# A hybrid attention decoder layer: scores issued one iteration sooner and behind the transposes, maxima first on VectorE, exponentials first on ScalarE

## The edit

TensorE makes the scores of unit v in iteration v (units 0 and 1 both in iteration 1), where it made those of unit v-1, and does so behind the transposes of unit v-2 and not ahead of them. VectorE takes the maxima of unit v-1 ahead of the outputs of unit v-4. ScalarE makes the exponential of unit v-1 ahead of the evacuation of the transposes of unit v-2. Buffers, banks, loads and all instructions stay as they were.

```diff
+def scores_at(v):
+
+    return [0, 1] if v == 1 else [v] if 1 < v < len(UNITS) else []
 ...
             filler(0, 0)
             for v in range(ITERATIONS):
-                if 0 <= v - 1 < n_units:
-                    score(v - 1)
                 if 0 <= v - 2 < n_units:
                     transpose_probs(v - 2)
+                for u in scores_at(v):
+                    score(u)
                 if v:
                     filler(v, 0)
 ...
+                if 0 <= v - 1 < n_units:
+                    unit_exp(v - 1)
                 if 0 <= v - 2 < n_units:
                     unit_pt(v - 2)
-                if 0 <= v - 1 < n_units:
-                    unit_exp(v - 1)
 ...
             for v in range(ITERATIONS):
+                if 0 <= v - 1 < n_units:
+                    unit_max(v - 1)
                 for u in outs_at(v):
                     unit_out(u)
-                if 0 <= v - 1 < n_units:
-                    unit_max(v - 1)
```

## What the kernel has to compute

```python
h = jnp.einsum('bsd,de->bse', x, w_in[l]) + b_in[l]
qa, ka, va, qb, kb, vb, qc, z = jnp.split(h, split_idx, axis=-1)
oa, _ = banded_causal_attention(rope(qa), rope(ka), va, SWA_WINDOW - 1, attn_sinks[l])
ob = dilated_attention(rope(qb), rope(kb), vb)      # pairs (128,1), (512,4), (2048,16)
mk, mv = jnp.split(jnp.einsum('bmd,de->bme', mem, w_mem[l]), 2, axis=-1)
oc = memory_attention(qc, mk, mv)
# each attention: p = exp(s - max(s)); o = (p / sum(p)) @ v, s = q @ k.T * HEAD_DIM**-0.5
y = jnp.concatenate([rms_normalize(oa), rms_normalize(ob), rms_normalize(oc)], axis=-1)
y = y * g_branch[l] * jax.nn.silu(z)
y = jnp.einsum('bse,ed->bsd', y, w_out[l])
x = layer_norm(DEEPNORM_ALPHA * x + y, ln_gain[l], ln_bias[l])
```

## The kernel as it stood

| | value |
|---|---|
| median time | 501.43 us |
| the profiled execution | 500.67 us, its span 498.5 us, granted clock 0.996 |
| TensorE matmul (PE) busy | 488.8 us (98%) |
| weight loads (PEld) busy | 448.3 us (90%) |
| VectorE (DVE) busy | 311.0 us (62%) |
| ScalarE (ACT) busy | 226.6 us (45%) |
| GpSimd (POOL) busy | 70.8 us (14%) |
| PE busy in 226 to 280 us | 54.00 of 54.00 us |
| PE busy in 340 to 400 us | 59.56 of 60.00 us |

### One profiled run, no edit

The page is one execution under the profiler, slowest core; times in us unless marked ns, Lnnn a source line. Parts: engine busy times, 40 slices in busy tenths (PEclk is TensorE's granted clock), DMA queues, the critical chain, the costliest instruction groups (busy, mean ns, idle before and its releaser), DMA issues.

```text
span 498.5 us, 9771 instructions
## 1 busy us (share of the span) xinstructions
PE 488.8 (98%) x3526; PEld 448.3 (90%) x3526; DVE 311.0 (62%) x893; ACT 226.6 (45%) x511; POOL 70.8 (14%) x52
## 2 busy tenths in 40 slices
PE   8999999999999999999999999999999999999994
PEld 7999999999999988888888888899888898888883
DVE  4878644557565853434534468876767868877734
ACT  5632222112211134564545659947374656454540
POOL 0000000000000000111101100023232323231414
PEclk9999999999999999999999999999999999999998
DMA  7984453547632344532331258723333424232022
GB/s 283 376 255 127 159 180 104 193 134 248 212 126 87 105 125 131 158 99 75 95 97 50 98 164 266 233 58 104 114 101 106 135 68 151 67 116 83 1 85 84
DMA packets 51838, 67.97 MB, mean 136 GB/s; under 512 B 9552, under 2 KB 41296, under 8 KB 51792
## 3 DMA queue, kind: packets, MB, share of 16 engines
q1 hardware_dynamic: 51216, 66.31, 41.6%
q10 hardware_dynamic: 576, 1.05, 0.6%
HBM read 51.31 MB, written 16.02 MB: 135 GB/s over the span
## 4 chain that ended last, share of the span: by engine, by line
PE 90%; DVE 3%; ACT 3%; DMA 1%; issue 1%; SPq 0%; DVEq 0%; ACTq 0%
PE long_ps L1032 16%; PE o_ps L979 10%; PE wide L846 8%; PE wide L845 8%; PE wide L844 8%; PE narrow L961 5%; PE long_ps L921 5%; PE long_ps L923 5%; PE long_ps L922 5%; PE wide L949 4%; PE wide L950 3%; PE wide L855 2%; PE wide L857 2%; PE wide L856 2%; DMA x_raw<-in_x_t 1%; PE narrow L1008 1%
## 5 line engine op out<-in xcount | busy, mean ns | idle before, releaser
L846 PE MATMUL wide<-x_hi,w_lo 128*128 128x256 f32 x320 | 89.6, 280 | 0.0
L844 PE MATMUL wide<-x_hi,w_hi 128*128 128x256 f32 x320 | 89.3, 279 | 0.0
L845 PE MATMUL wide<-x_lo,w_hi 128*128 128x256 f32 x320 | 89.3, 279 | 0.0
L845 PEld LDWEIGHTS wide<-x_lo,w_hi 128*128 128x128 f32 x320 | 60.2, 188 | 0.0
L846 PEld LDWEIGHTS wide<-x_hi,w_lo 128*128 128x128 f32 x320 | 60.1, 188 | 0.0
L1113 ACT ACTIVATE spill<-turn 128x512 fp32r<-128x512 f32 x21 | 13.3, 632 | 102.7 <-DVE turn L1349 76.6
L844 PEld LDWEIGHTS wide<-x_hi,w_hi 128*128 128x128 f32 x320 | 59.8, 187 | 0.0
L1622 POOL TENSOR_TENSOR g_lo<-g_raw,g_hi 128x1024 fp32r<-128x1024 f32 x6 | 14.3, 2387 | 268.5 <-ACT g_hi L1118 268.5
L1032 PE MATMUL long_ps<-wo_hi,y_hi 128*128 128x512 f32 (+1 forms) x128 | 52.2, 408 | 0.0
L1032 PE MATMUL long_ps<-wo_lo,y_hi 128*128 128x512 f32 (+1 forms) x128 | 51.4, 402 | 0.0
L1032 PE MATMUL long_ps<-wo_hi,y_lo 128*128 128x512 f32 (+1 forms) x128 | 50.8, 397 | 0.0
(11 more groups left out here) (189 smaller groups left out, 1234.4 us busy)
## 6 DMA issues: line engine op xcount, KB each, us to landing
q_spill<-spill SPq DMA_DIRECT2D x32, 256.0 KB, 2.5
q_pair<-q_spill SPq DMA_DIRECT2D x128, 64.0 KB, 2.0
w_raw<-in_w_qkv SPq DMA_DIRECT2D x12, 512.0 KB, 5.0
x_raw<-in_x_t SPq DMA_DIRECT2D x16, 256.0 KB, 8.0
g_raw<-in_w_gate SPq DMA_DIRECT2D x8, 512.0 KB, 4.1
q_pair<-q_spill SPq DMA_DIRECT2D x32, 128.0 KB, 2.8
q_pair<-q_spill SPq DMA_DIRECT2D x128, 32.0 KB, 1.8
wo_raw<-in_w_out SPq DMA_DIRECT2D x8, 512.0 KB, 4.7
```

The costliest lines, as they stand in the source:

```text
L844: pe.matmul(dst, w_hi[s][:, k, f], t_hi[:, k, cols], start=(k == 0), stop=False)
L845: pe.matmul(dst, w_hi[s][:, k, f], t_lo[:, k, cols], start=False, stop=False)
L846: mm = pe.matmul(dst, w_lo[s][:, k, f], t_hi[:, k, cols], start=False, stop=(k == KT - 1))
```

## Expected

TensorE's nearly gapless matmul stream was taken to bound the attention stage: 501.43 - 7.0 (fewer type changes) - 3.5 (waits for the exponential) = about 491 us. Predicted 491.0 us, 8 in 10 between 488.5 and 495.5.

## Measured

The edit hardly moved the run time (+0.5%).

The change made the kernel slower: 503.3 us (median of 20 runs, 500.27 to 505.59) against 500.89 us before (median of 20, 499.9 to 501.81), ratio 1.005 with a 95% interval of 1.0036 to 1.0064. The forecast was 491.0 us. The profiled execution took 500.27 us and is the fastest of the 20: its granted clock (the mean share of its full clock that TensorE was given) was 0.997, where others went down to 0.989. One more execution had 0.997 and took 500.82 us.

The account below looks back on a forecast made before the run.

Parts of the forecast that it names:

- The queries, the bank ring and the probability buffers give the earlier scores no wait that the transposes did not already have: Attention stage: scores made an iteration sooner meet no new wait for operands, banks or buffers; no cost was counted.
- One change from f32 to fp32r matmuls less in 79 iterations, at 0.088 us each, 7.0 us: TensorE in attention: scores behind transposes leave one costly f32-to-fp32r change per iteration instead of two, in iterations 2 to 80; 7.0 us.
- extra step: TensorE, filler behind transposes: first filler matmul holds the next back 0.32 us, the second only 0.23 us; 0.09 us more.
- Waits of the transposes for the exponential, of which nearly all should go, 3.5 us: TensorE before the transposes: of 5.0 us waiting in 12 places, earlier scores, maxima and exponentials save 3.5 us.
- The way to the other side that was named: VectorE normalises behind maxima, output bank frees later: 0.15 us in 79 iterations, 12 us, ending at 503 us; slower 0.05.

## Review

### Why the prediction was wrong

The forecast was 491 us, faster; the kernel took 503.3 us, slower. **The main cause of the outcome is that the loads of the queries came late.** The change makes the scores an iteration sooner, but left the loads of their operands where they were. With these loads issued sooner and everything else of the change kept, the kernel took 498.0 us, faster than the 501.0 us before: late queries cost 5.3 us, and this is what turned a gain of 3.0 us into a loss.

The traces say how. In two executions at a granted clock of 0.997, of the changed kernel (500.27 us) and of the one with timely queries (497.25 us), the steps from the transposes to the scores behind them add up to 5.2 and 2.2 us. These 3.0 us of waiting are as much as the whole difference of the two, and they use up the gain. The other 2.3 us of the 5.3 come from executions at a lower granted clock; the one of these that was traced has two stretches at half clock.

The loads explain the sign, and less than half of the miss of 12.3 us. The earlier scores brought 0.8 us and not 3.5, and their place behind the transposes 2.2 us and not 7.0. (These two and the 5.3 us are differences from one run to the next, so that they add up to the measured time by construction.) Even with its loads in time the kernel stays 7 us above the forecast.

- **"The queries, the bank ring and the probability buffers give the earlier scores no wait that the transposes did not already have": false for the queries, and this step decided the sign.** I had looked at the semaphores on buffers and banks, and not at when the load is issued. At the start of attention the queries of unit 2 are issued at 182.70 us, behind the last store of the projection. The scores that need them moved forward to about 184 us, and TensorE stood until 186.19. Near 320 us a load of queries behind seven 512 KB loads took 8.84 us and landed just too late once an iteration of lead was gone. With only the first queries sooner the kernel took 499.3 us, with all sooner 498.0 us.
- **The waits cost more than their length.** In an execution of 504.14 us TensorE ran at half clock for 3.41 us behind each of the two waits, its step between 512-column matmuls going from 0.23 to 0.43 us; by this pace that is about 1.7 us a time. Of the 20 executions of the changed kernel the five at a granted clock of 0.989 average 504.4 us, the nine at 0.991 to 0.993 503.5 us, the six at 0.995 or more 501.7 us. In the three variants with all queries in time all 18 executions had 0.996 or more. The Trainium skill, page "TensorE: Matmul & The Clock Gate", section "HAM oscillation — how this bites in real kernels", tells of a kernel in which the engine is throttled again while its matmuls wait for a DMA, so that the next burst begins at the slow clock. The trace agrees in part: PEclk is 0.50 from 187.38 to 190.79 us, but the burst behind the wait began at 186.09 us and ran its first 1.29 us at full clock. Half clock does not follow every wait: the kernel before with its first queries loaded one job later took 3.3 us longer (504.3 us) at a clock of 0.995 or more, with no such stretch in its trace; its waits made the products with the values 3.2 us late.
- **One change from f32 to fp32r matmuls less in 79 iterations, at 0.088 us each, 7.0 us: the mechanism was right, the size was off by a factor of three.** Moving the scores ahead of the transposes again, with all queries in time, took 500.25 us and not 498.01 us: the order is worth 2.2 us. The first filler matmul did lose its extra step (0.32 to 0.24 us); over the distances between the starts of matmuls in the traces of these two runs this adds up to 6.0 us. But I had counted one side of the seam, the place where the type changes. An fp32r matmul may start 83 ns (median) after the last product with the values, an f32 transpose only after 112 ns; with transposes now behind the products, 69 iterations pay 29 ns, 2.0 us. Transposes that follow the products are also 113 ns apart and not 109 (medians), 0.85 us in all. With waits and other small steps the two traces end 3.0 us apart (spans of 495.1 and 498.1 us); the medians differ by 2.2 us.
- **Waits of the transposes for the exponential, of which nearly all should go, 3.5 us: they went, but the time mostly came back.** TensorE's idle time before the transposes fell from 5.0 us in 12 places to 1.3 us in 3 once the queries were in time. Instead the products with the values waited 0.9 us for VectorE's outputs, and in the old order of TensorE's work the scores waited 0.7 us for an exponential. With timely queries, earlier scores in that old order took 500.25 us against 501.04 us before: 0.8 us, where 3.5 us were counted. The two new waits are part of what came back; what the rest went into no run separates.
- **The way to the other side that was named** (outputs behind maxima hold up the products with the values, 503 us) gave nearly the right time for a wrong reason, and so by luck. That wait exists once, 0.87 us at 450.35 us, and not 12 us. Putting the outputs first again made the kernel with timely queries 8.5 us slower (506.51 us): the transposes then wait 20.0 us in 30 places for exponentials, because VectorE stands for the products of one unit before it takes the maxima of another (92.5 us of such waits, against 61.9 us with the maxima first).

Open are: why a wait of about 2 us is followed by half clock in some executions and not in others; what the 29 ns consist of by which a transpose starts later behind the products than an fp32r matmul does; and the share of ScalarE's new order, which was not tried alone.

### What to carry to other kernels

Whoever moves a consumer forward in a software pipeline has to move the loads of its operands by as much, and to look for them in the issuing engine's program order: a load behind a store that waits, or behind big loads on the same queue, has less lead than its place in the loop says. A change of matmul type is to be counted from start to start on both of its sides, the step into the new type and the step behind its first matmul, since the one can give back part of what the other costs. A short stop of TensorE is to be priced at its length and, at times, a stretch of half clock behind it.

### What the runs showed of the hardware that was not expected

- In one execution of the changed kernel (granted clock 0.989), stops of TensorE with 1.9 and 1.4 us of idle time were each followed, 1.29 and 0.91 us later, by 3.41 us at 1.2 GHz (a step of 0.43 us instead of 0.23 us for a 512-column fp32r matmul). Another execution of the same program (0.997) had a stop of 1.8 us and no such stretch. The program's times spread from 500.27 to 505.59 us.
- A 64 KB transfer of queries took 8.84 us and not its usual 2.1 us (median) when it was issued behind seven 512 KB loads on the same queue.
- An fp32r matmul behind f32 products starts after 83 ns, an f32 transpose after 112 ns (medians), and behind that fp32r matmul the next starts after 0.31 us and not 0.23 us at 512 columns: the shorter step gives back about a third of what the longer one costs.
